# Sample attention in four column tiles of 32, output work between its stages, and three more places for cached values

**Trace summary.** How to read it: one execution, slowest core, us unless ns; L and a number is a source line. 1 busy time by engine, 2 the same in 40 slices (tenths; PEclk the granted TensorE clock), 3 DMA queues, 4 the chain that set the end, 5 groups by cost and what they waited for, 6 DMA issues and landing times.

```text
span 2180.7 us, 35690 instructions
## 1 busy us (share of the span) xinstructions
PE 2108.5 (97%) x14648; PEld 2055.0 (94%) x14648; DVE 1391.5 (64%) x1641; ACT 679.5 (31%) x1087; POOL 806.4 (37%) x580
## 2 busy tenths in 40 slices
PE   6999999999999999999999998998999999999997
PEld 5998899999999999999999976898999999999997
DVE  5558899689434343467664363479888886864763
ACT  5332222134333333011121181124333333433334
POOL 3014100012544444445454412355544444544541
PEclk9999999999999999999999999999999999999999
DMA  8522342212333325454511216322444439644322
GB/s 237 152 80 87 104 141 75 66 57 91 120 101 100 120 81 212 132 203 153 169 38 49 94 33 221 110 95 75 164 141 139 157 106 334 225 155 153 112 72 83
DMA packets 230384, 274.63 MB, mean 126 GB/s; under 512 B 9688, under 2 KB 182744, under 8 KB 228167
## 3 DMA queue, kind: packets, MB, share of 16 engines
q1 hardware_dynamic: 214134, 248.79, 35.2%
q10 hardware_dynamic: 15841, 23.66, 3.0%
q0 software_dynamic: 256, 0.01, 0.0%
HBM read 196.40 MB, written 76.49 MB: 125 GB/s over the span
## 4 chain that ended last, share of the span: by engine, by line
PE 84%; DVE 9%; ACT 2%; DMA 2%; issue 2%; ACTq 0%; POOL 0%; SPq 0%; DVEq 0%
PE PS L1267 35%; PE PS L1546 15%; PE PS L1741 14%; PE PS L1796 14%; DVE slots_d L2575 1%; PE PS L1619 1%; DMA raw_A<-in_w_ff 1%; DVE opnd L3179 1%; PE PS L1336 1%; DVE w_lo L2598 1%; PE PS L1298 1%; PE PS L1662 1%; PE PS L1649 1%; PE PS L1688 1%; PE PS L1384 1%
## 5 line engine op out<-in xcount | busy, mean ns | idle before, releaser
L1741 PE MATMUL PS<-opnd,slot 128*128 128x272 f32 x2688 | 341.0, 289 | 4.9 <-DVE opnd L3179 1.8
L1741 PEld LDWEIGHTS PS<-opnd,slot 128*128 128x128 f32 x2688 | 339.5, 189 | 6.2 <-issue 3.1
L1796 PE MATMUL PS<-opnd,slot 128*128 128x272 f32 x2640 | 333.9, 288 | 5.6 <-DVE opnd L3179 4.6
L1796 PEld LDWEIGHTS PS<-opnd,slot 128*128 128x128 f32 x2640 | 332.0, 188 | 6.5 <-DVE opnd L3179 5.3
L1117 POOL TENSOR_TENSOR slot<-raw_A,slot 128x512 fp32r<-128x512 f32 x160 | 241.5, 1517 | 238.0 <-ACT slot L1826 237.6
L1082 POOL TENSOR_TENSOR w_hi<-w_raw,ones 128x512 fp32r<-128x512 f32 x86 | 112.3, 1306 | 318.6 <-PE PS L1267 214.8
L1546 PE MATMUL PS<-g_opnd,g_slot 128*128 128x272 f32 x1536 | 196.3, 288 | 3.0 <-DVE g_opnd L2811 2.8
L1546 PEld LDWEIGHTS PS<-g_opnd,g_slot 128*128 128x128 f32 x1536 | 194.1, 188 | 3.6 <-POOL g_slot L1117 2.4
L1267 PE MATMUL PS<-h_hi,w_hi 128*128 128x364 f32 x744 | 167.7, 334 | 6.1 <-DVE w_lo L2598 5.8
L1267 PE MATMUL PS<-h_hi,w_lo 128*128 128x364 f32 x744 | 164.6, 330 | 0.0
L1267 PE MATMUL PS<-h_lo,w_hi 128*128 128x364 f32 x744 | 164.6, 330 | 0.0
(11 more groups left out here) (378 smaller groups left out, 3912.7 us busy)
## 6 DMA issues: line engine op xcount, KB each, us to landing
hid_scratch<-stage SPq DMA_DIRECT2D x16, 1904.0 KB, 6.6
opnd<-hid_scratch SPq DMA_DIRECT2D x56, 544.0 KB, 6.1
tmp<-hid_scratch SPq DMA_DIRECT2D x32, 544.0 KB, 3.9
w_raw<-in_w_in SPq DMA_DIRECT2D x32, 512.0 KB, 4.1
g_raw_A<-in_w_in SPq DMA_DIRECT2D x64, 256.0 KB, 4.7
raw_A<-in_w_ff SPq DMA_DIRECT2D x64, 256.0 KB, 3.1
raw_A<-in_w_ff SPq DMA_DIRECT2D x32, 512.0 KB, 5.2
branch_scratch<-oring ACTq DMA_DIRECT2D x16, 544.0 KB, 2.7
```

Of the source, the lines that this page charges most:

```text
L1741: mm = mmul(product_of(u, p)[:, c, :], w, x[:, HC * c:HC * c + HC], start=(j == 0 and e == 0), stop=(j == PAIRS - 1 and e == 2))
L1796: mm = mmul(product2_of(t)[:, c, :], w, x[:, part, HC * c:HC * c + HC], start=(j == 0 and e == 0), stop=(j == 2 * PAIRS - 1 and e == 2))
```

**Starting point.**

| | us |
|---|---|
| median of 3 runs | 2184.64 (2183.22 to 2189.39) |
| profiled execution | 2182.45 |
| its span | 2180.7 |
| PE busy | 2108.5, 97% |
| DVE busy | 1391.5, 64% |
| POOL busy | 806.4, 37% |
| ACT busy | 679.5, 31% |
| mean DMA rate | 126 GB/s |

**Reference program.**

```python
def cross_attend(h, k, v, w_q, w_o):
    Bn, L, _ = h.shape
    q = (h @ w_q).reshape(Bn, L, N_XHEADS, XHEAD_DIM)
    s = jnp.einsum('blhd,bmhd->bhlm', q, k).astype(jnp.float32) * (XHEAD_DIM ** -0.5)
    p = jax.nn.softmax(s, axis=-1).astype(v.dtype)
    o = jnp.einsum('bhlm,bmhd->blhd', p, v).reshape(Bn, L, D_MODEL)
    return o @ w_o

x = x + cross_attend(rmsnorm(x, norm_x_g), mem_k, mem_v, w_xq, w_xo)
x = x + sq_relu_mlp(rmsnorm(x, norm_ffn_g), w_ff1, w_ff2)
```

**Modification.** Batches are taken in the order 0, 4, 1, 5, 2, 6, 3, 7 (SAMPLE_ORDER), in pairs k of two. A field of queries (masked) or of probabilities (ptm) is 32 columns wide instead of 64, since only four batches now share one set of rows, and sample_rows(h, i) gives four column tiles of 32: two heads times the two batches of the pair. A group of 32 matmuls does a pair of batches; there are 4 groups of scores and 4 of values, where there were 8 groups of 16 each.

All eight masks fit in the cleared fields, so DVE writes all eight ahead of its last two o_lo, and no mask is cleared again. kt_s gets a third place. PE turns batch 0 between the last two attends, and ACT and DVE copy it ahead of the last o_hi and o_lo. Scores now follow the transposes of batches 2, 4, 6 and 7.

Chunk 1 of N_XO is cut: 3 of its 8 channel tiles stand ahead of the wait for sm_p, 2 between the transposes and the values, 2 after the values, 1 after the second transposes.

Values of the places i = 0 to 3 go to the ring as before; i = 4 to 6 go to v_late, over the sample's turned keys and v_hi, when all scores are done (ss_ready 4); i = 7 goes to the ring after the first pair of values (so_ready 1). They signal on xres_in and bulk_in, whose later counts are adapted.

```diff
 K_BANKS = [6, 7, 4, 5]
+SAMPLE_ORDER = [i // 2 + DEC_B // 2 * (i % 2) for i in range(DEC_B)]
+GROUP = N_SAMPLE // 2
...
     kt_lo = at("kt_lo", [P, KT, N_MEM], Q[1] + 40960, F32R)
-    kt_s = at("kt_s", [P, 2, KT, N_MEM], Q[1] + 32768)
+    kt_s = at("kt_s", [P, 3, KT, N_MEM], Q[1] + 32768)
+    v_late = at("v_late", [P, 3, MT * D_MODEL], Q[1] + 32768)
...
-    ptm = at("ptm", [P, DEC_B, 2 * HEADS * N_SAMPLE], Q[1] + 49152)
+    ptm = at("ptm", [P, DEC_B, 2 * HEADS * GROUP], Q[1] + 57344)
...
-        return bulk_in[r], 16 * (len(range(r, 18, 4)) + i + 1)
+        return bulk_in[r], 16 * (len(range(r, 15, 4)) + i + 1)
...
-    def sample_half(h):
-        return slice(N_SAMPLE * (h % 2), N_SAMPLE * (h % 2) + N_SAMPLE)
+    def cached_values(i):
+        if i in (4, 5, 6):
+            return v_late[:, i - 4, :], (xres_in[i - 4], 32)
+        n = 10 + i if i < 4 else 14
+        return kvring[:, n % 4, :], (bulk_in[n % 4], 16 * (n // 4 + 1))
+    def sample_rows(h, i):
+        r0 = N_SAMPLE * (h % 2) + GROUP * (i % 2)
+        return slice(r0, r0 + GROUP)
+    def own_tokens(i):
+        r0 = DEC_L * (SAMPLE_ORDER[i] % (DEC_B // 2))
+        return slice(r0, r0 + DEC_L)
+    def masked(i):
+        return qm[i // 2][:, KT * GROUP * (i % 2):KT * GROUP * (i % 2 + 1)].rearrange("p (k t) -> p k t", k=KT)
...
         def kv_load(n):
-            if n < 2:
-                src = kv_dram[n]
-            else:
-                name = "cache_mem_k" if n < 10 else "cache_mem_v"
-                src = a[name][0, (n - 2) % 8].rearrange("m h d -> m (h d)")
+            src = kv_dram[n] if n < 2 else a["cache_mem_k"][0, SAMPLE_ORDER[n - 2]].rearrange("m h d -> m (h d)")
...
+        def values_load(i):
+            dst, (sem, count) = cached_values(i)
+            if i < 4:
+                sp.wait_ge(ks_t, i + 5)
+            elif i < 7:
+                sp.wait_ge(ss_ready, DEC_B // 2)
+            else:
+                sp.wait_ge(so_ready, 1)
+            sp.dma_start(dst.rearrange("p (m d) -> p m d", m=MT),
+                         a["cache_mem_v"][0, SAMPLE_ORDER[i]].rearrange("m h d -> m (h d)").rearrange("(m p) d -> p m d", p=P)).then_inc(sem, 16)
...
         square(S_XO, w_sq["w_xo"], 0, 2)
-        for n in (5, 4, *range(6, 18)):
+        for n in (5, 4, *range(6, 10)):
...
-            elif n < 14:
+            else:
...
-            else:
-                sp.wait_ge(so_ready, n - 13)
...
+        for i in range(DEC_B):
+            values_load(i)
...
+        def keys_turned(b):
+            n = 2 + b
+            pe.wait_ge(bulk_in[n % 4], 16 * (n // 4 + 1))
+            for kt in range(KT):
+                for mt in range(MT):
+                    mm = tr(PS[:, kt // 2, (2 * (kt % 2) + mt) * P:(2 * (kt % 2) + mt + 1) * P],
+                            kvring[:, n % 4, mt * D_MODEL + kt * P:mt * D_MODEL + (kt + 1) * P], ident[:, :])
+            mm.then_inc(ks_t, 1)
...
                 mm.then_inc(pt_ready, 1)
+            if u == 35:
+                pe.wait_ge(e_ready, 32)
+                keys_turned(0)
...
-        def sample_scores(b):
-            pe.wait_ge(ks_a, b + 1)
-            pe.wait_ge(ks_d, b + 1)
-            pe.wait_ge(qm_ready, b + 1)
+        def sample_scores(k):
+            pe.wait_ge(ks_a, 2 * k + 2)
+            pe.wait_ge(ks_d, 2 * k + 2)
+            pe.wait_ge(qm_ready, DEC_B)
...
-                    for h in (2 * pair, 2 * pair + 1):
+                    for h, i in itertools.product((2 * pair, 2 * pair + 1), (2 * k, 2 * k + 1)):
...
-                        mm = mmul(PS[sample_half(h), 4 + pair, 0:N_MEM], qm[b % 4][:, d * N_SAMPLE:(d + 1) * N_SAMPLE],
-                                  kt_s[:, b % 2, d, :], start=(b == 0 and dt == 0), stop=(b == 7 and dt == 1))
+                        mm = mmul(PS[sample_rows(h, i), 4 + pair, 0:N_MEM], masked(i)[:, d, :], kt_s[:, i % 3, d, :],
+                                  start=(k == 0 and dt == 0), stop=(k == 3 and dt == 1))
...
-        pe.wait_ge(e_ready, 32)
-        for b in range(DEC_B):
-            n = 2 + b
-            pe.wait_ge(bulk_in[n % 4], 16 * (n // 4 + 1))
-            if b >= 1:
-                pe.wait_ge(ks_a, b)
-                pe.wait_ge(ks_d, b)
-            for kt in range(KT):
-                for mt in range(MT):
-                    mm = tr(PS[:, kt // 2, (2 * (kt % 2) + mt) * P:(2 * (kt % 2) + mt + 1) * P],
-                            kvring[:, n % 4, mt * D_MODEL + kt * P:mt * D_MODEL + (kt + 1) * P], ident[:, :])
-            mm.then_inc(ks_t, 1)
-            if b == 1:
+        for i in range(1, DEC_B):
+            pe.wait_ge(ks_a, i)
+            pe.wait_ge(ks_d, i)
+            keys_turned(i)
+            if i == 2:
...
-            if b >= 1:
-                sample_scores(b - 1)
-        sample_scores(DEC_B - 1)
+            if i >= 2 and i % 2 == 0:
+                sample_scores(i // 2 - 1)
+        sample_scores(DEC_B // 2 - 1)
...
+        product_chunk(N_XO, S_XO, 1, mv_hi, mv_lo, kts=range(0, 3))
...
-        for b in range(DEC_B):
-            n = 10 + b
-            pe.wait_ge(bulk_in[n % 4], 16 * (n // 4 + 1))
-            if b == 0:
+        product_chunk(N_XO, S_XO, 1, mv_hi, mv_lo, kts=range(3, 5))
+        for k in range(DEC_B // 2):
+            for i in (2 * k, 2 * k + 1):
+                pe.wait_ge(*cached_values(i)[1])
+            if k == 0:
...
-                    for h in (2 * pair, 2 * pair + 1):
+                    for h, i in itertools.product((2 * pair, 2 * pair + 1), (2 * k, 2 * k + 1)):
...
-                        mm = mmul(PS[sample_half(h), 4 + pair, 0:HEAD_DIM], ptm[:, b, j * N_SAMPLE:(j + 1) * N_SAMPLE],
-                                  kvring[:, n % 4, v0:v0 + HEAD_DIM], start=(b == 0 and mt == 0),
-                                  stop=(b == 7 and mt == 1))
+                        mm = mmul(PS[sample_rows(h, i), 4 + pair, 0:HEAD_DIM], ptm[:, i, j * GROUP:(j + 1) * GROUP],
+                                  cached_values(i)[0][:, v0:v0 + HEAD_DIM], start=(k == 0 and mt == 0),
+                                  stop=(k == 3 and mt == 1))
...
-        product_chunk(N_XO, S_XO, 1, mv_hi, mv_lo)
+        product_chunk(N_XO, S_XO, 1, mv_hi, mv_lo, kts=range(5, 7))
...
+        product_chunk(N_XO, S_XO, 1, mv_hi, mv_lo, kts=range(7, 8))
...
         scale = HEAD_DIM ** -0.5
+        def keys_copied(b):
+            act.wait_ge(ks_t, b + 1)
+            if b >= 3:
+                act.wait_ge(ss_ready, (b - 3) // 2 + 1)
+            copy(flat(kt_s[:, b % 3, 0:4, :]), flat(PS[:, 0:2, :])).then_inc(ks_a, 1)
...
+            if v == 38:
+                keys_copied(0)
...
-        for b in range(DEC_B):
-            act.wait_ge(ks_t, b + 1)
-            if b >= 2:
-                act.wait_ge(ss_ready, b - 1)
-            copy(flat(kt_s[:, b % 2, 0:4, :]), flat(PS[:, 0:2, :])).then_inc(ks_a, 1)
+        for b in range(1, DEC_B):
+            keys_copied(b)
...
-        act.wait_ge(so_ready, DEC_B)
+        act.wait_ge(so_ready, DEC_B // 2)
...
-        def masked_query(b):
-            q3 = qm[b % 4][:, :].rearrange("p (k t) -> p k t", k=KT)
-            if b >= 4:
-                dve.wait_ge(ss_ready, b - 3)
-                link(v.memset(q3[:, :, DEC_L * (b - 4):DEC_L * (b - 3)], 0.0))
-            s0 = SEQ + DEC_L * b
-            v.tensor_tensor(q3[:, :, DEC_L * b:DEC_L * (b + 1)], mv_hi[:, :, s0:s0 + DEC_L].bitcast(F32),
+        def masked_query(i):
+            s0 = SEQ + DEC_L * SAMPLE_ORDER[i]
+            v.tensor_tensor(masked(i)[:, :, own_tokens(i)], mv_hi[:, :, s0:s0 + DEC_L].bitcast(F32),
...
+        def keys_copied(b):
+            dve.wait_ge(ks_t, b + 1)
+            if b >= 3:
+                dve.wait_ge(ss_ready, (b - 3) // 2 + 1)
+            v.tensor_copy(flat(kt_s[:, b % 3, 4:8, :]), flat(PS[:, 2:4, :])).then_inc(ks_d, 1)
...
+            if w_ == 39:
+                keys_copied(0)
...
                 dve.wait_ge(qm_zero, 1)
-                for b in range(4):
-                    masked_query(b)
+                for i in range(DEC_B):
+                    masked_query(i)
...
-        for b in range(DEC_B):
-            dve.wait_ge(ks_t, b + 1)
-            if b >= 2:
-                dve.wait_ge(ss_ready, b - 1)
-            v.tensor_copy(flat(kt_s[:, b % 2, 4:8, :]), flat(PS[:, 2:4, :])).then_inc(ks_d, 1)
-            if b >= 4:
-                masked_query(b)
-        dve.wait_ge(ss_ready, DEC_B)
+        for b in range(1, DEC_B):
+            keys_copied(b)
+        dve.wait_ge(ss_ready, DEC_B // 2)
...
         blocks = PS[:, 3, :].rearrange("p (j t) -> p j t", t=n64)
-        for b in range(DEC_B):
-            ins = v.tensor_copy(ptm[:, b, :].rearrange("p (j t) -> p j t", t=n64)[:, :, DEC_L * b:DEC_L * (b + 1)],
-                                blocks[:, :, DEC_L * b:DEC_L * (b + 1)])
+        for i in range(DEC_B):
+            t0 = DEC_L * SAMPLE_ORDER[i]
```

(4 more changed lines are left out.)

**Effect.** The edit hardly moved the run time (-0.48%).

The changed kernel takes 2173.64 us in the median of its first five runs (2172.09 to 2175.85), against 2184.64 for the kernel before: a ratio of 0.9952, 95% interval 0.9935 to 0.9968. Six further runs, beside runs of the kernel before of their own, gave 2170.10 us (2167.13 to 2171.05) against 2183.42, a ratio of 0.9937 (0.9925 to 0.9949). So 11 and 13 us are gained, where 14.4 were forecast.

A forecast was written before the change was run, and what follows sets the result against it. TensorE (PE), busy for 97% of the span, was taken as the bound. Scores -2.6, softmax 0, values -10.4 and tail -3.0 make -16.0; clock +1.6 gives -14.4: 2168.0 us profiled, 2170.2 median, range 2165.5 to 2178.

The forecast's parts named there:

- Four tiles: Score and value matmuls: four column tiles run fully together, a quad costing what a pair does, 32 matmuls in 1.88 us.
- Rivals (a) to (c): Quads as slow as two pairs (chance 0.11), partly together at 0.25 to 0.40 us (0.11), or slower still (0.06).
- Start of the stage: Batch 0 turned in the first hole, so batch 1 starts at 1313.7 instead of 1316.04: -2.3 us.
- Late load: Batch 2's keys use ring slot 0; the load lands at 1318.5, PE waits and starts at 1318.6: +1.6 us.
- The clock: After the 2.9 us hole ahead of batch 2, one clock fall to 0.50 over some 3.4 us: +1.6 us.
- Rest of the scores: Scores end at 1341.7 instead of 1344.24; halved matmuls save 7.5 us, three bare copies return over half: -2.6 us.
- Softmax and tail: Softmax 0, 7.4 us from last score to values; tail after values 3.1 us instead of 6.09: -3.0 us.
- Values: Values stage 8.8 or 8.9 us instead of 19.28, three more places loading early, both clock falls gone: -10.4 us.
- Rival (d): Value loads still bind, SP in order; the eighth at +8.8 costs 2 us, giving 2172 us; chance 0.12.
- The median: Profiled execution 2.2 us below the median of 2184.64, so 2168.0 us for a profile and 2170.2 as a median.
- The fall at 1473.92: In the FFN after the stage, a 0.50 clock that may not come at another moment: 0 to -1.7 us.
- What would show it wrong: Quads above 0.3 us, a w_lo wait in the stage after the values, or PE idling in the FFN by the gain.

The follow-up runs named there:

- The experiment with exchanged places: Changed kernel with the key ring places of batches 2 and 3 exchanged; 2166.74 us, ratio 0.9928 to the kernel before.
- The experiment with the chunk whole: Changed kernel with chunk 1 of the output product in one piece behind the values again; 2174.06 us, ratio 0.9956 to the kernel before.
- the second profiles: Kernel before and changed kernel, both unchanged, profiled once more; medians 2183.95 and 2170.10 us, chunk 2 at +69.6 and +53.4.
- the three swapped kernels: From the changed kernels with key places of batches 2 and 3 exchanged, some also with masks or eighth value load moved; ratios of that group 0.9919 to 0.9944.
- two orders: Changed kernel with score and value matmuls reordered: by batch (two tiles in turn), 2175.84 us, ratio 0.9959; by tile (one tile after another), 2187.80 us in one run.

**Why the prediction was right, and where not.**

The direction, the size and, but for the clock, the working of the stage held; the forecast of 2170.2 us lies just above the second median, 2170.10, and 3.4 us below the first, 2173.64. By its steps:

- **Four tiles.** Taken: 1.88 us per 32. Measured: 1.86. Rivals (a) to (c) fell. The weight loads, on the same rows of the array, last 110 ns and lie under the matmuls:

```profile
L1689 PEld LDWEIGHTS PS<-kt_s,qm x128: 106/110/110, 1326.4 to 1347.1; 128*32 128x32 f32 x128
L1689 PE MATMUL PS<-kt_s,qm x128: 376/379/403, 1326.4 to 1347.3; 128*32 128x256 f32 x128
```

  By the rule of the Trainium skill that was weighed ("TensorE: Matmul & The Clock Gate", "The mechanism"), that only another row group lets a load overlap, they could not; the trace of four tiles disagrees as that of two did. The same section also names a load to the background weight buffer as one that goes ahead of running matmuls; whether these loads are of that kind, no run here shows.
- **Start of the stage.** Batch 1 at +5.6; forecast 1313.7 - 1308.0 = +5.7. The masks cost 1.17 us for eight.
- **Late load.** Batch 2 at +10.5; forecast +10.6. The experiment with exchanged places took these 1.6 us away.
- **The clock.** This step missed: 1.6 us were booked for a fall behind the hole, and neither profile of the changed kernel has one, though PE is busy for only 0.40 of the 3.40 us there. A hole longer than those behind which the clock fell before is not enough to make it fall; which executions get it is open. Without that term the sum is -16.0, and the stage gave -15.8.
- **Rest of the scores.** Scores end at 1347.69, +33.65; forecast 1341.7 - 1308.0 = +33.7. The three bare copies are there, behind ACT at 1330.30 and twice more, 1.3 us each.
- **Softmax and tail.** 7.45 and 3.05 us, against 7.4 and 3.1. The experiment with the chunk whole lost 6.1 us where the prediction books 3.0 for the tail, since open holes brought the clock down as well. The prediction has the end of those falls under the values.
- **Values.** 9.1 us against 8.9: the last load took 5.06 us and not 4.9. Rival (d) did not occur.
- **The median.** The step from profile to median failed. The sum was added to the median of 2184.64 as though the rest of the program took the same time in each execution, and it does not: the fall at 541 costs 2.7 to 3.3 us where it comes, and the one near 1860 up to 3.5 with the wait ahead of it. The medians moved by 11.0 and 13.3 us where the stage gave 15.8 and, between the second profiles, 16.2; where the rest goes in the executions that were not profiled stays open.
- **The fall at 1473.92.** Neither profile of the changed kernel has it, as was held possible. But the price of up to 1.7 us was wrong: from chunk 2 to the last matmul the kernels before took 792.4 and 792.8 us with it, the changed one 792.0 without, and the three swapped kernels without any fall there 792.6 to 792.7. It costs nothing that these profiles show.
- **What would show it wrong.** None of the three signs came: a group took 1.86 us, nothing waited for w_lo behind the values, and behind chunk 2 the FFN took no more time than before, except where the clock fell near 1860.

So two misses, of -1.6 in the stage (it gave 15.8, not 14.4) and of +2.5 to +4.8 in the step to the median, stand against each other, and the closeness of 2170.2 owes something to that luck.

**What to carry to other kernels.**

Tiles of TensorE that work side by side are won by the order of the instructions as much as by the tiling: deal neighbours to different tiles. Price a moved step by what becomes late next (here one key load ate half of an early start), and look at which places of a ring come free first before deciding who waits for them. And compare two kernels stage by stage from a common event: a total of 2180 us with a few clock falls in it hides 5 us, where the stage came out alike to 0.6 us or better in two profiles of the same kernel.

**What the runs showed of the hardware.**

- Four column tiles of 32 with 256 float32 columns each go at the pace of one: 8 steps of 0.216 us per 32 records. Within a step the records of different tiles start 6 to 7 ns apart, the second in some steps up to 35 ns after the first.
- As far as two orders show it, about four records of a busy tile may wait before PE holds up other tiles: 12 steps by batch, 20 by tile.
- After the same hole of 3.0 to 3.3 us the granted clock fell in four profiles and stayed in two. Its price behind this hole was 1.6 us over 3.4 us at 0.50. One fall of 3.4 us behind chunk 2, near 1474, cost nothing that the time to the last matmul shows.
- DVE's small two-input instructions took 0.15 us each beside an idle POOL or its memset, and 0.51 in the mean beside POOL's two-input ones: three of eight ran until POOL's instruction ended, 1.1 to 1.3 us.
